# Rotary scores as two 64-row products in different row groups of TensorE

## The edit

The rotary score products of a head and query block (512 and 256 keys, two instructions each, 128 rows of which 64 are zero) become products over 64 rows. The 768 keys are split into two halves of 384, one for each bank. The rotary part of the first 384 keys lies in partitions 0 to 63, that of the last 384 in partitions 64 to 127; the rotary part of the queries lies in both. Each half is multiplied in two parts of 192 keys, alternating between the row groups. For this the rotary tail of each query and key row is written twice, the turn of the tails has 128 instead of 64 columns, the row maximum and the exponential read two banks of 384 columns, and the zero fills of the padding go.

```diff
+KEYS_2 = TOK // 2
...
-PADS = 6
+PADS = 4
...
-        m_k2T = [arena.take(a + 7 * K, TOK) for a in m_at]
+        m_k2T = [arena.take(a + 7 * K, KEYS_2) for a in m_at]
...
-        m_nrm = arena.take(190.5 * K, 3, QK)
-        m_raw = arena.take(190.5 * K + 3 * QK, 2, NOPE)
+        m_nrm = arena.take(190.5 * K, 3, NOPE + 2 * ROPE)
+        m_raw = arena.take(104.5 * K, 2, NOPE)
...
+        SM2 = [SM[:, c * NB:c * NB + KEYS_2] for c in range(2)]
+        SM_KEYS = SM[:].rearrange("p (a b) -> p a b", b=NB)[:, :, 0:KEYS_2]
...
-                pe.transpose(TR[0:ROPE, P:2 * P], m_nrm[:, i % 3, NOPE:QK], ident[:]).then_inc(tr_full, 1)
+                pe.transpose(TR[:, P:2 * P], m_nrm[:, i % 3, NOPE:NOPE + 2 * ROPE], ident[:]).then_inc(tr_full, 1)
...
-                    for lo, width in ((0, SEQ), (SEQ, CTX)):
-                        pe.matmul(SM[:, lo:lo + width], m_qT[a][:, cols], m_kT[a][:, lo:lo + width], start=True, stop=False)
-                        mm = pe.matmul(SM[:, lo:lo + width], m_q2T[a][:, cols], m_k2T[a][:, lo:lo + width],
-                                       start=False, stop=True)
+                    for c in range(2):
+                        pe.matmul(SM2[c], m_qT[a][:, cols], m_kT[a][:, c * KEYS_2:(c + 1) * KEYS_2], start=True, stop=False)
+                    for part in range(2):
+                        keys = slice(part * KEYS_2 // 2, (part + 1) * KEYS_2 // 2)
+                        for c in range(2):
+                            half = slice(c * ROPE, (c + 1) * ROPE)
+                            mm = pe.matmul(SM2[c][:, keys], m_q2T[a][half, cols], m_k2T[a][half, keys], start=False, stop=(part == 1))
...
-                    sc.activation(probs_m, SM[:, 0:TOK], ACT.Exp, bias=nmx[:, 0:1], scale=q_rs[:, c:c + 1],
+                    sc.activation(probs_m.rearrange("p (a b) -> p a b", b=KEYS_2), SM_KEYS, ACT.Exp, bias=nmx[:, 0:1], scale=q_rs[:, c:c + 1],
...
-                return po.tensor_tensor(dst, scratch[:, 0, :], scratch[:, 1, :], ALU.add)
+                turned, crossed = scratch[:, 0, :], scratch[:, 1, :]
+                if twice:
+                    turned, crossed = (a.unsqueeze(1).broadcast_to([P, 2, ROPE]) for a in (turned, crossed))
+                return po.tensor_tensor(dst, turned, crossed, ALU.add)
...
-                po.memset(m_q2T[a][ROPE:P, :], 0.0).then_inc(pads_set, 1)
-                po.memset(m_k2T[a][ROPE:P, :], 0.0).then_inc(pads_set, 1)
...
-                ve.tensor_scalar(m_nrm[:, i % 3, NOPE:QK], kpe_rot[:, i - LT, :], one, None, ALU.mult).then_inc(m_nrmd, 1)
+                both = m_nrm[:, i % 3, NOPE:NOPE + 2 * ROPE].rearrange("p (a b) -> p a b", b=ROPE)
+                ve.tensor_scalar(both, kpe_rot[:, i - LT, :].unsqueeze(1).broadcast_to([P, 2, ROPE]), one, None,
+                                 ALU.mult).then_inc(m_nrmd, 1)
...
-                    ve.tensor_copy(m_q2T[a][0:ROPE, cols], TR[0:ROPE, P:2 * P]).then_inc(tr_free, 1)
+                    ve.tensor_copy(m_q2T[a][:, cols], TR[:, P:2 * P]).then_inc(tr_free, 1)
...
-                    ve.tensor_copy(m_k2T[a][0:ROPE, cols], TR[0:ROPE, P:2 * P]).then_inc(tr_free, 1)
+                    ve.tensor_copy(m_k2T[a][half, at:at + P], TR[half, P:2 * P]).then_inc(tr_free, 1)
...
-                ve.tensor_reduce(mx[:, 0:1], SM[:, 0:TOK], AX.X, ALU.max).then_inc(mx_part, 1)
+                ve.tensor_reduce(mx[:, 0:1], SM_KEYS, AX.XY, ALU.max).then_inc(mx_part, 1)
```

More of the change, by code:

```diff
@@ L1406, in _, with rotate @@
             root(x_ms, x_rstd, ss_step, AT)
-            def rotate(dst, rows, tile, scratch, done, n0):
+            def rotate(dst, rows, tile, scratch, done, n0, twice=False):
                 half = ROPE // 2
@@ L1460, in root_prep @@
                     tail = m_nrm[:, i % 3, NOPE:QK]
-                    rotate(tail, tail, i, rope_t, rope_part, 3 * (LT + r)).then_inc(m_rope, 1)
+                    both = m_nrm[:, i % 3, NOPE:NOPE + 2 * ROPE].rearrange("p (a b) -> p a b", b=ROPE)
+                    rotate(both, tail, i, rope_t, rope_part, 3 * (LT + r), twice=True).then_inc(m_rope, 1)
                 else:
@@ L1477, in pads @@
                 po.wait_ge(pads_set, PADS * a + 4)
-                po.memset(m_q2T[a][ROPE:P, :], 0.0).then_inc(pads_set, 1)
-                po.memset(m_k2T[a][ROPE:P, :], 0.0).then_inc(pads_set, 1)
-                po.wait_ge(pads_set, PADS * a + 6)
             po.wait_ge(const_in, 16)
@@ L1656, in take_prep @@
                 if i < LT:
-                    ve.tensor_tensor(m_nrm[:, i % 3, :], MJ[:, 0:QK], gq_b[:], ALU.mult).then_inc(mj_taken, 1)
+                    ve.tensor_tensor(m_nrm[:, i % 3, 0:QK], MJ[:, 0:QK], gq_b[:], ALU.mult).then_inc(mj_taken, 1)
                 else:
@@ L1675, in turned_prep @@
                     ve.tensor_copy(m_qT[a][:, cols], TR[:, 0:P])
-                    ve.tensor_copy(m_q2T[a][0:ROPE, cols], TR[0:ROPE, P:2 * P]).then_inc(tr_free, 1)
+                    ve.tensor_copy(m_q2T[a][:, cols], TR[:, P:2 * P]).then_inc(tr_free, 1)
                 else:
                     cols = slice((i - LT) * P, (i - LT + 1) * P)
+                    c, at = divmod((i - LT) * P, KEYS_2)
+                    half = slice(c * ROPE, (c + 1) * ROPE)
                     ve.tensor_scalar(m_kT[a][:, cols], TR[:, 0:P], gk_nope[:, 0:1], None, ALU.mult)
-                    ve.tensor_copy(m_k2T[a][0:ROPE, cols], TR[0:ROPE, P:2 * P]).then_inc(tr_free, 1)
+                    ve.tensor_copy(m_k2T[a][half, at:at + P], TR[half, P:2 * P]).then_inc(tr_free, 1)
             ve.wait_ge(gains_set, 2)
```

## The computation

```python
def mla_q(p, g_qa, w_qb, g_q, cos, sin):
    q = (rms_norm(p[..., :MLA_Q_RANK], g_qa) @ w_qb).reshape(B, T, MLA_HEADS, MLA_QK_DIM)   # 128 + 64
    return rope_tail(rms_norm(q, g_q), cos, sin)        # rotates the last 64

def dense_attn_with_ctx(q, k, v, k_ctx, v_ctx, scale):
    k_all = jnp.concatenate([k, k_ctx], axis=1)         # 512 + 256 keys
    v_all = jnp.concatenate([v, v_ctx], axis=1)
    s = jnp.einsum('bqhd,bkhd->bhqk', qi, k_all) * scale   # per block of 128 queries
    return jnp.einsum('bhqk,bkhd->bqhd', softmax(s), v_all)
```

## The kernel as it stood

| | |
|---|---|
| median of 3 runs | 2109.36 us (2107.9 to 2110.19) |
| the profiled execution: its own time / its span | 2108.67 us / 2106.8 us |
| mean granted TensorE clock | 0.984 |
| TensorE products busy | 1964.0 us (93%) |
| TensorE weight loads busy | 1252.1 us (59%) |
| VectorE / ScalarE / GpSimd busy | 830.9 / 427.0 / 170.0 us |
| HBM read | 583.27 MB |

### One profiled run, no edit

One profiled execution on the slowest core, in us unless ns is written; L12 is line 12 of the kernel. 1 busy time (PEld: TensorE's weight loads), 2 busy tenths in 40 slices (PEclk: granted clock), 3 DMA queues, 4 the chain that ended last, 5 costly groups with the idle time before them and its releaser, 6 DMA issues.

```text
span 2106.8 us, 25739 instructions
## 1 busy us (share of the span) xinstructions
PE 1964.0 (93%) x10090; PEld 1252.1 (59%) x10090; DVE 830.9 (39%) x1721; ACT 427.0 (20%) x1141; POOL 170.0 (8%) x405
## 2 busy tenths in 40 slices
PE   4899999999999999989996999999989999999988
PEld 2578788878777777768885453434435353434432
DVE  5547877772255555534444022131303121121303
ACT  4223223212155555532222000000000000000000
POOL 0003112101132222200000000000000000000000
PEclk9999999999999999999997999999999999999998
DMA  9947888783121111122227899999999999999998
GB/s 403 408 149 273 320 290 296 273 285 133 51 96 64 44 44 44 62 113 81 98 94 308 334 386 402 427 428 428 428 427 427 429 427 427 427 428 428 428 428 311
DMA packets 75207, 597.53 MB, mean 284 GB/s; under 512 B 7360, under 2 KB 25024, under 8 KB 32336
## 3 DMA queue, kind: packets, MB, share of 16 engines
q1 hardware_dynamic: 62496, 586.92, 69.2%
q10 hardware_dynamic: 12592, 8.98, 1.3%
HBM read 583.27 MB, written 12.60 MB: 283 GB/s over the span
## 4 chain that ended last, share of the span: by engine, by line
PE 52%; DMA 10%; DVE 2%; ACT 1%; issue 1%; POOL 0%; DVEq 0%; ACTq 0%
PE SM L1083 8%; DMA arena<-in_w_gate_up 8%; PE TM L1083 8%; PE TM L1111 5%; PE SM L1111 5%; PE TR L1041 3%; PE MJ L1041 3%; PE TM L904 1%; PE SM L873 1%; PE SM L874 1%; DMA arena<-in_w_down 1%; PE SN L1070 1%; PE MJ L805 1%; PE MJ L809 1%; PE SM L945 1%
## 5 line engine op out<-in xcount | busy, mean ns | idle before, releaser
L1083 PE MATMUL SM<-arena 128*64 128x512 f32 x1024 | 246.3, 601 | 34.5 <-DMA arena<-in_w_gate_up 34.0
L1083 PE MATMUL TM<-arena 128*64 128x512 f32 x1024 | 242.5, 593 | 0.0
L1640 DVE SCALAR_TENSOR_TENSOR arena<-arena,csil 128x512 f32<-128x512 f32 x240 | 180.4, 752 | 46.2 <-DMA arena<-in_w_mod 37.9
L1083 PEld LDWEIGHTS SM<-arena 128*64 128x64 f32 x1024 | 70.7, 137 | 176.3 <-issue 175.3
L1083 PEld LDWEIGHTS TM<-arena 128*64 128x64 f32 x1024 | 76.7, 137 | 143.7 <-issue 138.9
L1111 PE MATMUL TM<-arena 128*64 128x512 f32 x512 | 116.9, 599 | 0.1
L1111 PE MATMUL SM<-arena 128*64 128x512 f32 x512 | 116.1, 608 | 0.9 <-DVE arena L1948 0.9
L1377 ACT CAST y_hi<-arena 128x512 fp32r<-128x512 f32 x32 | 19.8, 619 | 387.3 <-DVE arena L1909 386.7
L1165 ACT ACTIVATE wh<-wr 128x2048 fp32r<-128x2048 f32 (+1 forms) x32 | 58.7, 1835 | 192.3 <-PE TN L708 139.3
L706 PE MATMUL SM<-wh,h_hi 128*128 128x512 f32 (+1 forms) x224 | 89.4, 399 | 7.8 <-DVE h_lo L1588 7.8
L1383 ACT CAST memberT<-MJ 128x512 fp32r<-128x512 f32 x8 | 4.7, 586 | 430.4 <-PE MJ L1056 430.4
(11 more groups left out here) (320 smaller groups left out, 3540.8 us busy)
## 6 DMA issues: line engine op xcount, KB each, us to landing
arena<-in_w_gate_up SPq DMA_DIRECT2D x128, 2048.0 KB, 17.3
arena<-in_w_down SPq DMA_DIRECT2D x64, 2048.0 KB, 25.5
arena<-in_w_mod SPq DMA_DIRECT2D x96, 1024.0 KB, 5.4
wr<-in_w_na SPq DMA_DIRECT2D x24, 1024.0 KB, 6.9
wor<-in_w_out SPq DMA_DIRECT2D x8, 2048.0 KB, 7.9
xT<-in_tokens_t SPq DMA_DIRECT2D x4, 1536.0 KB, 12.6
arena<-in_w_qkv SPq DMA_DIRECT2D x8, 640.0 KB, 5.5
wr<-in_w_qa SPq DMA_DIRECT2D x4, 1024.0 KB, 11.7
```

The costliest lines, as they stand in the source:

```text
L1083: mm = pe.matmul(GU[b][64 * e:64 * e + CAP, :], xsT[:, k, 64 * e:64 * e + CAP], w[:, 2 * (b // 2) + e, (b % 2) * NB:(b % 2 + 1) * NB], sta ...
L1640: ve.scalar_tensor_tensor(acc, row, c, acc, ALU.mult, ALU.add).then_inc(mod_step, 1)
```

## Forecast, written ahead of the run

The prediction took TensorE to bound attention: 2109.4 us, less 14 for rotary products in paired row groups, plus 1.5 for wider key tails, gave about 2097 us, range 2091 to 2111 us; faster 0.70, same 0.17, slower 0.13.

## Timing with the edit

Run time stayed within half a per cent, down by 0.29%.

| | before | after |
|---|---|---|
| median of 9 runs | 2110.19 us (2106.08 to 2112.42) | 2104.09 us (2099.53 to 2106.94) |
| ratio | | 0.9971, 95% interval 0.9962 to 0.9980 |
| span of the profiled execution | 2106.8 us | 2097.7 us |
| TensorE clock of that execution | 0.984 | 0.986 |

What follows compares the result with a forecast made beforehand.

Steps and rivals of the forecast that it cites:

- TensorE sets the pace in attention: Attention, 750 to 800 us: TensorE is busy 48.12 of 50 us, so what leaves its queue should leave the span.
- The two row groups run at the same time: Rotary score products: different row groups overlap, as the skill says; no profile row showed it; fully paired about 2090 us.
- Eight instructions fill five slots in program order: Rotary part of a unit: 0.80 us, or 0.90 us by weight loads, instead of 1.29 us; saves 12.5 to 15.7 us over 32.
- The array emptying at each change of height: Between 128 and 64 rows in each attention unit: 0.16 us, twice a unit, plus 10 us; not in the sum.
- the unlikely case: Attention scores: row groups do not overlap and the array empties at each height change, about 2120 us; slower had 0.13.
- emptying with overlap: Attention scores: the array empties at height changes while the row groups still overlap; some 2107 us, no chance of its own.
- Wider key tails cost 1 to 2 us: VectorE ahead of a turn TensorE waits for: doubled key tails write 128 instead of 64 columns, 1 to 2 us allowed.

## Review

### Why the prediction was wrong in its size

The direction held: the kernel got faster, 2104.09 us against 2110.19 us, and the time lay in the stated range of 2091 to 2111 us. The size did not: some 12.5 us were forecast, 6.1 us came (4 to 8 by the interval). Main cause: **each unit loses 0.36 us where TensorE goes from 128-row to 64-row products and back**, over half of the 0.64 us that the paired products bring. The sum had no term for it.

- *TensorE sets the pace in attention, so what leaves its queue leaves the span.* This held. In the stretch from 750 to 800 us TensorE stayed busy for 47.70 of 50 us at a granted clock of 1.00, as before, and attention took 6.7 us less.
- *The two row groups run at the same time.* This held. With all four rotary products in one row group the kernel took 2124.39 us, and a unit's rotary part 1.49 us instead of 0.85 us. The Trainium skill ("TensorE: Matmul & The Clock Gate", Part 3: Packing small matmuls — row/col tiling) says that products in different row groups run concurrently. The trace agrees: pairs start within 7 ns.
- *Eight instructions fill five slots in program order, 0.80 us, or wait for eight weight loads, 0.90 us.* This failed, on the pessimistic side. The second instruction of a product does not hold back the first of the next, and the loads of the two groups run side by side too. With two rotary products of 384 keys instead of four of 192 a unit's rotary part took the same 0.85 us. The pairs alone take four slots, 0.65 us. That the whole part measured 0.85 us, between the 0.80 and the 0.90 us of the forecast, is luck: the forecast counted a fifth slot, or a wait for loads, that did not occur, and lacked 0.20 us of way in and way out that did.
- *The array emptying at each change of height belongs to the unlikely case.* This failed; it is the step that made the forecast too large. The prediction priced it, 0.16 us twice a unit, and named 2107 us for emptying with overlap, but left it out of the sum. It happens in every unit: the last 128-row instruction ahead of the change fills a slot of 0.32 us, and the first weight load behind it starts 0.41 us after that instruction. Without a change of height the load started 0.32 us ahead of its product, with one 2 ns ahead. Against the kernel with full rows in the same layout a unit loses 93 ns on the plain products (1386 against 1293 ns), 205 ns around the pairs (851 against 646, half of 1293) and 57 ns at the turn behind them (166 against 109 ns): 355 ns, about 0.36 us. With four changes per unit instead of two the kernel took 2116.87 us, 12.8 us more than with two. The Trainium skill ("TensorEngine Tiling (Array Packing)", Tiling Modes, Key Properties) states that changing the tiling mode drains TensorE; these runs agree, and 0.36 to 0.41 us per pair of changes is the price here.
- *Wider key tails cost 1 to 2 us.* This held in size: in the layout of the change, but with 128-row products, the units fell back by 1.42 us in all. About 0.8 us of it arises at the turns of the key tails and 0.6 us ahead of the first scores of a head, both behind VectorE.

The account: 0.64 less 0.36 is about 0.29 us per unit (289 ns, unrounded). The forecast had 0.39 to 0.49 us, and the rotary part alone did save 0.44 us (1.29 to 0.85); what the sum lacked beside it are the 0.15 us that a unit loses on the plain products ahead and at the turn behind, 4.8 us over 32 units. Two of the 32 units gain nothing, since TensorE waits right behind their scores: the first for the transfer of the next head's weights, the eleventh for VectorE, whose wait at the turn grows by what the scores save and a little more. The eleventh, before and then after:

```profile
689.95 0.30 PE L824 MATMUL TR<-cst,arena 128*128 128x128 f32 x1 [1.40 <-DVE arena L1668]
```

```profile
688.96 0.30 PE L827 MATMUL TR<-cst,arena 128*128 128x128 f32 x1 [1.87 <-DVE arena L1676]
```

Thirty units make 8.7 us, less 1.4 us for the layout 7.3 us; the trace shows 6.7 us over attention and the medians 6.1 us. The remaining 0.6 us within attention was not followed up.

The price could have been seen ahead, at a change of width instead of height. The trace of the kernel before has packed products in its first stage, four 32-column products side by side, between full products of 128 columns. The products there, at a granted clock of 1.00:

```profile
54.42 0.40 PE L708 MATMUL TM<-wh,h_lo 128*128 128x512 f32 x1
54.75 1.07 PE L687 MATMUL TM<-arena,csil 128*32 128x512 f32 x8
55.74 0.50 PE L706 MATMUL SM<-wh,h_hi 128*128 128x512 f32 x1
56.08 0.39 PE L707 MATMUL SM<-wl,h_hi 128*128 128x512 f32 x1
56.31 0.39 PE L708 MATMUL SM<-wh,h_lo 128*128 128x512 f32 x1
```

Their weight loads:

```profile
54.74 0.16 PEld L687 LDWEIGHTS TM<-arena,csil 128*32 128x32 f32 x8 [0.37 <-issue]
55.74 0.19 PEld L706 LDWEIGHTS SM<-wh,h_hi 128*128 128x128 f32 x1 [0.84 <-issue]
55.85 0.19 PEld L707 LDWEIGHTS SM<-wl,h_hi 128*128 128x128 f32 x1
```

The loads on the way in (54.74) and on the way out (55.74) start with their products, while the next one (55.85) is 0.23 us ahead of its own (56.08). A full product here takes 0.23 us to the next start (56.08 to 56.31), but the one ahead of the burst 0.33 us and the first behind it 0.34 us; the eight packed ones take 0.99 us, where two slots of four at a time are 0.86 us (in longer bursts a slot is 0.43 us). Together this is 0.34 us for one way in and back. Fewer columns alone do not show it: in attention a turn with 64 columns stood between 128-column products at the full pace of 0.11 us each.

### What to carry to other kernels

Packing half-height products in pairs halves their time (0.65 us instead of 1.29 us for those of a unit), but count the changes between full and packed products, and charge the 0.36 to 0.41 us measured here for each way in and back; a burst has to save more than that before it pays. Spreading the same products over twice as many bursts turned the gain of 6.1 us into a loss of 7.3 us. Gathering them into longer bursts should do the opposite; that was not tried here. And look for a stage of the same kernel that already does what the change does, or something near it: its rows can price the change before it is built.

### What the runs showed of the hardware

- A float32 product shows as two instructions with a weight load each, and the two instructions of products in different row groups interleave: first with first, second with second, each pair starting within 7 ns.
- In one row group, too, the next load runs under the product ahead: eight rotary instructions in one group kept a distance of 0.16 us, and from the second on a load started 0.16 us ahead of its product. It is the change of height that stops the load ahead, not the half height.
- A 64-row product takes as long as a 128-row one of the same width: with 192 columns the instructions of either height kept a distance of 0.16 us.
- A change between 128-row and 64-row products cost 0.36 to 0.41 us for one way in and back: about 0.10 us ahead of the first packed instruction, 0.10 us ahead of the second pair, 0.10 us ahead of the first full instruction, and 0.06 us (a turn) to 0.10 us (a product of 192 columns) ahead of the second one.
